# Two transformer blocks on one core: the last two down units of each feed-forward block by token tile, and the last activation's split ahead of the next stage's weights

**Trace summary.** How to read it: one execution, slowest core, us unless ns; L and a number is a source line. 1 busy time by engine, 2 the same in 40 slices (tenths; PEclk the granted TensorE clock), 3 DMA queues, 4 the chain that set the end, 5 groups by cost and what they waited for, 6 DMA issues and landing times.

```text
span 1394.8 us, 17017 instructions
## 1 busy us (share of the span) xinstructions
PE 1350.5 (97%) x6155; PEld 1101.7 (79%) x6155; DVE 767.0 (55%) x863; ACT 656.1 (47%) x924; POOL 92.3 (7%) x154
## 2 busy tenths in 40 slices
PE   6999989999999999999999999999999998999998
PEld 5777768888888888788788887888888766788886
DVE  5662556545464554667655456555445645754554
ACT  5553545344454344545633444553443644644333
POOL 4231100000000000010100001000000201100000
PEclk9995999999999999999999999999999989999999
DMA  9440336555656555464665555555555430565551
GB/s 322 158 169 0 122 91 211 180 181 190 193 167 191 193 181 183 149 216 148 205 201 180 181 196 180 181 180 182 181 189 195 143 121 1 180 215 192 180 180 61
DMA packets 163469, 236.03 MB, mean 169 GB/s; under 512 B 7728, under 2 KB 120552, under 8 KB 163424
## 3 DMA queue, kind: packets, MB, share of 16 engines
q1 hardware_dynamic: 160864, 228.62, 50.2%
q0 software_dynamic: 1840, 4.64, 1.0%
q10 hardware_dynamic: 720, 2.17, 0.4%
HBM read 234.35 MB, written 1.05 MB: 169 GB/s over the span
## 4 chain that ended last, share of the span: by engine, by line
PE 92%; ACT 3%; DVE 3%; DMA 2%; issue 1%; POOL 0%; SPq 0%; DVEq 0%; POOLq 0%; ACTq 0%
PE B L1246 20%; PE B L1248 20%; PE B L1247 20%; PE B L1526 7%; PE B L1528 7%; PE B L1527 7%; PE T L1539 2%; PE B L1669 1%; DMA w_raw<-in_w_in 1%; PE B L1409 1%; DVE w_lo L821 1%; ACT w_hi L486 1%; DMA w_raw<-in_w_mem_kv 1%; ACT xt_hi L499 1%; ACT junk L508 1%
## 5 line engine op out<-in xcount | busy, mean ns | idle before, releaser
L821 DVE TENSOR_TENSOR w_lo<-w_raw,w_hi 128x2048 fp32r<-128x2048 f32 x217 | 498.1, 2297 | 310.3 <-ACT w_hi L486 310.3
L1246 PE MATMUL B<-w_hi,xt_lo 128*128 128x512 f32 x1296 | 518.0, 400 | 14.4 <-DVE xt_lo L836 13.9
L1248 PE MATMUL B<-w_hi,xt_hi 128*128 128x512 f32 x1296 | 508.0, 392 | 0.0
L1247 PE MATMUL B<-w_lo,xt_hi 128*128 128x512 f32 x1296 | 506.7, 391 | 0.0
L486 ACT ACTIVATE w_hi<-w_raw 128x2048 fp32r<-128x2048 f32 x217 | 415.2, 1914 | 180.2 <-PE B L1528 131.1
L1246 PEld LDWEIGHTS B<-w_hi,xt_lo 128*128 128x128 f32 x1296 | 245.0, 189 | 68.5 <-issue 10.5
L1248 PEld LDWEIGHTS B<-w_hi,xt_hi 128*128 128x128 f32 x1296 | 244.4, 189 | 52.8
L1247 PEld LDWEIGHTS B<-w_lo,xt_hi 128*128 128x128 f32 x1296 | 245.2, 189 | 47.4
L1526 PE MATMUL B<-w_hi,act_lo 128*128 128x512 f32 x400 | 156.1, 390 | 0.0
L1528 PE MATMUL B<-w_hi,act_hi 128*128 128x512 f32 x400 | 155.6, 389 | 0.0
L1527 PE MATMUL B<-w_lo,act_hi 128*128 128x512 f32 x400 | 155.6, 389 | 0.0
(11 more groups left out here) (230 smaller groups left out, 789.2 us busy)
## 6 DMA issues: line engine op xcount, KB each, us to landing
w_raw<-in_ffn_w_gu SPq DMA_DIRECT2D x176, 512.0 KB, 4.7
w_raw<-in_ffn_w_down SPq DMA_DIRECT2D x88, 512.0 KB, 3.9
w_raw<-in_w_gate_up SPq DMA_DIRECT2D x44, 512.0 KB, 4.7
w_raw<-in_conv_w_in SPq DMA_DIRECT2D x24, 512.0 KB, 4.5
w_raw<-in_w_down SPq DMA_DIRECT2D x22, 512.0 KB, 3.7
w_raw<-in_w_in SPq DMA_DIRECT2D x16, 512.0 KB, 4.8
w_raw<-in_w_kv SPq DMA_DIRECT2D x16, 512.0 KB, 4.8
w_raw<-in_w_mem_kv SPq DMA_DIRECT2D x8, 512.0 KB, 12.8
```

What stands on the lines that cost most here:

```text
L821: dve.tensor_tensor(wlo[slot][:, :], raw[slot][:, :], whi[slot][:, :].bitcast(F32), ALU.subtract)\
L1246: pe.matmul(bank[:, :], xlo[:, k, x], whi[s][:, c], start=first, stop=False)
L1247: pe.matmul(bank[:, :], xhi[:, k, x], wlo[s][:, c], start=False, stop=False)
L1248: return pe.matmul(bank[:, :], xhi[:, k, x], whi[s][:, c], start=False, stop=last)
```

**Starting point.**

- timed runs, median (lowest to highest): 1395.73 us (1394.19 to 1405.68)
- profiled execution: span: 1394.8 us
- mean granted TensorE clock: 0.979 of full speed
- TensorE matmul busy: 1350.5 us (97%), 6155 instructions
- VectorE busy: 767.0 us (55%)
- ScalarE busy: 656.1 us (47%)
- GpSimd busy: 92.3 us (7%)
- weight split, high part, ScalarE (line 486): x217, 1914 ns each
- weight split, low part, VectorE (line 821): x217, 2297 ns each
- activation split, ScalarE (686) and VectorE (1063): x50, 600 and 691 ns each

**Task.**

```python
# once, in the first block
hn = rmsnorm(h, g_ffn[l])
gu = jnp.einsum('bsd,df->bsf', hn, w_gate_up[l])
act = jax.nn.silu(gu[..., :D_FF]) * gu[..., D_FF:]
h = h + jnp.einsum('bsf,fd->bsd', act, w_down[l])

# four times, in the second block (two layers, two each)
def swiglu(x, w_gu, w_down):
    gate, up = jnp.split(x @ w_gu, 2, axis=-1)
    return (jax.nn.silu(gate) * up) @ w_down

h = h + 0.5 * rmsnorm_2(swiglu(rmsnorm_2(h, g[0]), ffn_w_gu[l, 0], ffn_w_down[l, 0]), g[1])
```

**Modification.** In each of the five blocks the last down product of unit u (tile 1, second half), with the release of that unit's slot, is put behind the two tile 0 products of the last unit. On ScalarE and VectorE the split of unit u0 + 33, the first unit of the next stage, is put behind the split of the last activation (`act_out`); u0 + 34 follows it as before. Units past 217 don't exist, so the last block has neither.

```diff
@@ ScalarE, ffn @@
                     split(v + 3 * i + 3, (v + 3) % RING, i + (v + 3) // RING)
                     gate_of(i + 1, v + 3 * i + 1, GU)
-                    if not (last and v + 3 * i + 4 >= UNITS):
+                    if not last:
                         split(v + 3 * i + 4, (v + 4) % RING, i + (v + 4) // RING)
...
                 act_out(FJ - 1, last_hi)
-                split_at(u0 + 34)
+                split_at(u0 + 33, u0 + 34)
@@ TensorE, ffn @@
                 down(u % RING, 1, 0)
-                down(u % RING, 1, 1).then_inc(w_used, 1)
                 down_ready(last, FJ - 1)
                 down(last % RING, 0, 0, last=True).then_inc(tok0_done, 1)
                 down(last % RING, 0, 1, last=True).then_inc(tok0_done, 1)
+                down(u % RING, 1, 1).then_inc(w_used, 1)
                 down(last % RING, 1, 0, last=True)
                 down(last % RING, 1, 1, last=True).then_inc(w_used, 1)
```

**Outcome.** Change in run time: +1.0%.

The changed kernel took 1412.24 us (median of 4 runs, 1411.1 to 1425.08), the kernel before 1394.96 us beside it (1393.6 to 1405.68). The ratio is 1.0104, with a 95% interval of 1.0058 to 1.0151: slower by about 1%. The profiled execution has a span of 1409.3 us, 14.5 us more than before.

The account below looks back on a forecast made before the run. TensorE, busy 97% of the span, was taken to bound the kernel, so only its waits could change. Later h adds 3 x 2.8 + 2.5 = 10.9 us, giving 1406.5 us, 0.8% slower, range 1402 to 1411.

Parts of the forecast that it names:

- the direction: Whole kernel: 0.8% slower; chances 0.01 for faster by over 1%, 0.81 within 1%, 0.18 slower by over 1%.
- the waits: Ends of the first four blocks: h late behind TensorE's last product, 2.8 us in each of three, 2.5 us in the first.
- the clock: TensorE behind the block ends: the prediction gave no term for half clock; its sum had waits alone.
- the sum of token tile 0: Block ends: ready 1.4 us earlier, but nothing gained, as VectorE has the low part of the weights ahead of h.
- The outcome held likeliest: Whole kernel: time within 1% of before, chance 0.81.
- The last activation: Block ends: its split, now ahead of the weight split on both engines, just covers TensorE wanting it one product sooner.
- the end of the kernel: Last block: no next weights; its end hangs on token tile 1's squares after the last product, which don't move.

**Why the prediction was right on the direction and the waits, and short on the clock.**

**The cause of the outcome.** The slot of down unit u comes free two products later, and the next stage's second weight unit, whose split VectorE has ahead of its update of h, needs that slot. So h comes later, TensorE waits for it, and behind the longer waits runs at half clock for a while. With the release alone moved, and every product in its old place, the kernel took 1425.2 us (four runs), as the changed kernel did in its one run with the same mean clock of 0.963 (1425.1 us), and 21.4 us more than the 1403.8 us of before. With the release one product late and not two, the loss was 7.5 to 9.6 us. With the order of the splits alone it was 2 to 3 us; its profile has GpSimd's work ahead of h take 6.4 us instead of 4.7 at the end of one block, which is not so in the changed kernel. The new order of products costs through its release.

**The waits: right.** The prediction expected h 2.8 us late in three blocks and 2.5 us in the first, 10.9 us. The waits of TensorE for h grew from 2.7 to 11.2 us in the three (2.8 us each) and from none to 2.3 us in the first, 10.8 us. That the sum of token tile 0 is done 1.4 us sooner brought nothing, as was said: VectorE has the weights' low part first. With h ahead of that split three of the four blocks no longer waited for h, and the kernel took 1410.3 us in its runs with the long stretch, 15 us under the 1425.1 us; the 6.5 us that stayed over before are 3.3 us of waits, above all for the low part of h, which now stands behind the split, and up to 2.6 us of clock. In the fourth block VectorE's split is not the only route: there GpSimd also waits for the slot, and VectorE's update of h for GpSimd's row factor, so that with h ahead of the split TensorE still waited 1.8 us for h.

**The clock: missed.** The prediction's sum had waits alone. A TensorE that idles 3.7 us and not 0.8 was granted half its clock in a part of what follows: the clock was 0.83, 0.66, 0.83 and 0.83 in 10 us windows at the four ends, where it had been full, worth at most 8.5 us. With matmuls that nobody reads in the wait, and h just as late, the clock stayed full and the kernel took 1403.7 us, against 1411.4 us without them (runs with the short stretch in the attention): 7.7 us. So of the 17 us that the change costs by the times, nearly 8 are clock behind the blocks, and 9 are left for the waits and all the rest. The Trainium skill, "TensorE: Matmul & The Clock Gate", section "What's actually happening", says that the gate sets TensorE's clock by how busy it has been recently, at one of two levels, 1.2 or 2.4 GHz. The trace agrees: matmuls behind the wait start 0.43 us apart instead of 0.23, and filling the wait takes that away.

**The size and the chances.** 1406.5 us was predicted, within 1402 to 1411. The ratio on the 1395.73 us of before gives 1410.2 us, near the upper end, and the median of the changed kernel's own runs, 1412.24 us, lies 1.2 us above it. That the range held is in part luck: the profile of the changed kernel has 8.5 us of clock that the sum lacked, and lacks 5.2 us of half clock that the kernel before had at the start of the attention, which nobody forecast. The outcome held likeliest, within 1%, with 0.81, was too sure: the ratio is 1.0104, with an interval on both sides of 1.01, and 1.2% when short-stretch runs are compared.

**The last activation and the end of the kernel: nearly right.** The new order of the splits was said to just cover that the last activation is wanted a product sooner. It covers most of it: TensorE's first matmul on it starts 0.51 us behind the one before, where 0.24 us was usual, in all five blocks, some 0.27 us each and 1.4 us in all. With the splits in their old order four of the blocks waited 1.2 us for it. Behind the fifth block nothing was expected, as the end hangs on the squares of token tile 1. The lag grows there from 14.07 us in the middle of the block to 14.5 us at the end, 0.27 us of it by this wait.

**Still open.** What decides between the short and the long stretch of half clock in the attention, which alone is worth 9 us: the kernel before has both in nearly equal numbers, with the release moved alone four of four runs had the long one, and with the products' order alone none of four did. Nor is it shown which waits bring half clock behind them and which don't.

**What to carry to other kernels.**

When a product is moved, look at what its instruction releases as well as at what it makes: here the sum was done 1.4 us sooner and the slot 2.8 us later, and the second one was on the path, by way of an engine that takes its work in order. Look for every engine that waits for the same release: here GpSimd was a second one. Put on the bill of a new wait of TensorE, beside the wait, the clock behind it, which here added nearly as much again. A cheap test for that is to fill the wait with matmuls that nobody reads: here it gave back 7.7 us.

**What the runs showed of the hardware.**

- A wait of 2.3 to 3.9 us in an otherwise busy TensorE was followed by a stretch at half clock at each of the four block ends of the changed kernel; waits for h of 0.8 to 1.1 us, as before, were followed by none. With the release one product late, even the first block's wait of 1.1 us, and 0.4 us for `xt_lo` behind it, had one (clock 0.83 over 10 us), while with h ahead of the split a wait of 1.7 us for `xt_lo` had none at the ends of the second and third block (clock 1.00). So the length of the wait alone does not tell it.
- GpSimd's four 128x128 copies of `ident` took 1.2 to 1.3 us while VectorE wrote no low part of weights, and 3.4 or 5.1 us in the groups that one or two such writes ran across. What slows them is not shown.
- The kernel before has two times, 9 us apart, with mean clocks of 0.980 and 0.972. Traces of other kernels here show where: with the release moved alone, 45 us of the attention ran at 0.58, and in the changed kernel's profile 35 us of it ran at 0.90:

```profile
1180.00:1215.00 35.00, 30.52 (x138) 24.53 (x138) 21.41 (x38) 16.89 (x35) 3.29 (x6) 0.90 0.28 90
```

A comparison of few runs can be off by that much when the two kernels' runs fall into the two kinds unequally.
